# Hybrid trunk step: two experts at fixed places, one modulation batch loaded later, and the router weight applied where an expert tile leaves the banks

### What is the reference?

```python
def trunk(x, c, ...):
    cs = silu(c)
    for i in range(2):
        mod = cs @ w_mod[i] + b_mod[i]                      # w_mod[i]: 1024 x 6144
        sh1, sc1, g1, sh2, sc2, g2 = split(mod, 6)
        h = rmsnorm(x, norm_g[i, 0]) * (1 + sc1) + sh1
        mix = pool_mixer(h) if i == 0 else recurrent_block(h)   # layer 0, layer 1
        x = x + g1 * mix
        h2 = rmsnorm(x, norm_g[i, 1]) * (1 + sc2) + sh2
        x = x + g2 * moe(h2, ...)
    return rmsnorm(x, final_g), ...

def moe(t, ...):                                            # 16 experts, two for each row
    scores = softmax(t @ router_w)
    idx = top 2 of (scores + router_b) inside the best of 4 groups
    wts = scores[idx] / sum(scores[idx])
    # for each row: the sum over its two experts e of
    #   wts[e] * ((silu(t @ w_gate[e]) * (t @ w_up[e])) @ w_down[e])
```

### What does the change do?

- The first two experts get fixed places (three each) that are used first by the tiles, so their 12 pieces are loaded without the order; in layer 1 the loads go to slots that the recurrent block has given back. The other 14 are ranked by count as before. The tiles stay 11.
- `w_mod` batch 5 goes before batch 4; batch 4 is loaded behind the expert weights of layer 0 and multiplied after the scale of layer 1's first norm. The multiplication of batch 3 moves from the pool mixer to the routing.
- The router weights of an expert tile's rows are brought to its places by three bfloat16 parts and a matmul, and the prompt gate is spread over the partitions. A tile leaves its banks multiplied by both, on VectorE alone (before, ScalarE copied one half). The second pass adds two rows; its weighting and the prompt gate go.
- Squares and means for the norms are taken as the chunks of `xT` become ready. In the first norm they come before the modulation.
- `htok` and `x_row` have five buffers, not two. Semaphores are merged.

The core of the diff:

```diff
-    GROUP_CAPS = [4] * 3 + [3] * 6 + [2] * 7
-    GROUP_OF = [p for p, n in enumerate(GROUP_CAPS) for _ in range(n)]
+    FIXED = 2
+    RANKED = NE - FIXED
+    GROUP_CAPS = [4] * 3 + [3] * 5 + [2] * 5 + [1] + [3] * FIXED
+    PLACE_ORDER = [*range(RANKED, NE), *range(RANKED)]
+    GROUP_OF = [p for p in PLACE_ORDER for _ in range(GROUP_CAPS[p])]
...
+    MOD_ORDER = [0, 1, 2, 3, 5, 4]
+    AHEAD = 5 * SPB
...
+            def load_fixed(l, u):
+                p, part, h = u
+                x = SLOT[u]
+                if l == 0:
+                    sp.wait_ge(mod_used, MOD_LAST[x])
+                elif x < 2:
+                    sp.wait_ge(o_added, 2 * DC)
+                else:
+                    sp.wait_ge(lru_used, max(x // 2 + 1, 4 if x < 4 else 0))
+                load_piece(l, p - RANKED, 2 * part + h, piece[x], piece_loaded[x])
...
-            load_mod(1, range(NSL))
+            load_mod(range(NSL, AHEAD))
             load_moe(0)
             load_overflow(0)
+            load_mod(range(AHEAD, LATE_SPLIT))
             load_second(0)
+            load_mod(range(LATE_SPLIT, DEPTH * NSL))
             load_lru(0)
...
@@ pe, pool_mix
                 mod_turn(2)
-                mod(3)
-                mod_turn(3)
+                mean_pool(1)
@@ pe, moe
                 sample_logits(l)
+                if l == 0:
+                    mod(3)
...
                 if l == 0:
-                    mod(5)
-                    mod_turn(5)
+                    mod(4)
+                    mod_turn(4)
+                for c in range(DC):
+                    pe.matmul(bank[(3, 6)[c // 4]][:, c % 4 * P:(c % 4 + 1) * P],
+                              gateT[:, l, 1, c, 0:1].to_broadcast([P, P]), ident[:, :], start=True, stop=True)
+                pe.wait_ge(r["weights_in"], l + 1)
+                for i in range(2 * NT):
+                    w = TW[i % NT]
+                    last = pe.matmul(bank[2][:, 2 * NL:5 * NL], place_1h[0:w, i, :], weight_rows[0:w, i, :],
+                                     start=(i == 0), stop=(i == 2 * NT - 1))
@@ pe, second pass of layer 0
                     last.then_inc(r["y_turned"], 1)
+                    if j == NPT - 1:
+                        mean_tiles(2, [0])
+                mean_tiles(2, [1])
+                mean_tiles(2, [2, 3])
+                mean_samples(2)
@@ pe, order of the stages
-            mean(2)
+            spread_root(2)
+            pe.wait_ge(silu_c, 3)
+            mod(5)
             stage_end(pe, "pe")
             lru()
-            mean(3)
+            spread_root(3)
@@ act, moe and its second pass
-                        if j >= 2:
-                            act.wait_ge(x_rows_stored[j % 2], 16 * (j // 2))
...
-                    act.wait_ge(q["y_done"], n * 3 + 2)
-                    ys_free()
-                    act.copy(ys[b][:, 0:HALF], bank[2][:, :]).then_inc(q["ys_copied"], 1)
...
-                    act.activation(ysum_c[j % 2][0:w, :], yl[j][0][0:w, :], ACT.Copy,
-                                   scale=wts[0:w, 0, j:j + 1]).then_inc(r["y_scaled"], 1)
+                    act.activation(hT[:, :, j * P:(j + 1) * P], xT[:, :, j * P:(j + 1) * P], ACT.Square)...
@@ dve, list of places
+                tt(w_rest, weight, w_hi, ALU.subtract)
+                own(dve.tensor_copy(w_mid, w_rest))
+                tt(w_low, w_rest, w_mid, ALU.subtract)
+                for k, part in enumerate((w_hi, w_mid, w_low)):
+                    ins = dve.tensor_tensor(weight_rows[:, :, k * NL:(k + 1) * NL], reached[:, :, 0:NL], spread(part, NL), ALU.mult)
@@ dve, expert tile
-                    dve.tensor_copy(ys[b][:, HALF:D], bank[3][:, :]).then_inc(q["ys_copied"], 1)
+                    dve.tensor_scalar(ys[b], gate_b, info[:, 0, 1:2], info[:, 0, 2:3], ALU.mult, ALU.add
+                                      ).then_inc(q["gate_put"], 1)
+                    dve.wait_ge(q["gate_put"], n + 1)
+                    for h in range(2):
+                        dve.wait_ge(q["y_done"], n * 3 + 2 + h)
+                        part = slice(h * HALF, (h + 1) * HALF)
+                        dve.scalar_tensor_tensor(ys[b][:, part], bank[2 + h][:, :], info[:, 0, 0:1], ys[b][:, part],
+                                                 ALU.mult, ALU.mult).then_inc(q["ys_copied"], 1)
@@ dve, second passes
-                        for c in range(DC):
-                            ins = dve.scalar_tensor_tensor(xT[:, c, j * P:(j + 1) * P], bks[c // 4][:, c % 4, :],
-                                                           gateT[:, l, 1, c, 0:1], xT[:, c, j * P:(j + 1) * P],
-                                                           ALU.mult, ALU.add)
+                        dve.tensor_tensor(xT[:, :, j * P:(j + 1) * P], xT[:, :, j * P:(j + 1) * P], both_banks, ALU.add
+                                          ).then_inc(r["y_added"], 1)
...
-                        dve.tensor_tensor(y, y, gate_last[j][0:w, :], ALU.mult).then_inc(last_gated, 1)
+                        if j == NPT:
+                            tt(y, y, gate_last[0:w, :], ALU.mult)
```

More of the change, by code:

```diff
@@ L99, in hybrid_trunk_kernel @@
     SLOT = {u: x for x in range(XRING) for u in HELD[x]}
+    LATE_SLOTS = sorted(range(4, MRING), key=lambda x: LAST_USE[HELD[x][-1]])
+    MOD_SLOT = [u % MRING for u in range(AHEAD)] + LATE_SLOTS
+    LATE_SPLIT = AHEAD + sum(LAST_USE[HELD[x][-1]] <= LAST_USE[HELD[LATE_SLOTS[-1]][-1]] - 2 for x in LATE_SLOTS)
+    MOD_LAST = {MOD_SLOT[u]: u + 1 for u in range(AHEAD)}
+    assert len(MOD_SLOT) == DEPTH * NSL
     with ExitStack() as ctx:
@@ L349, in hybrid_trunk_kernel, with mod_loads @@
         ts = {n: sem(f"t_{n}") for n in TILE}
-        ov = [{n: sem(f"o{l}_{n}") for n in TILE + ["loaded"] if n not in ("gathered1", "scattered1")} for l in range(DEPTH)]
+        ov = [{n: sem(f"o{l}_{n}") for n in TILE + ["loaded", "info"] if n not in ("gathered1", "scattered1")} for l in range(DEPTH)]
         def loads_ahead(l, x):
             if l == 0:
-                return DEPTH * NSL // MRING if x < MRING else 0
-            return loads_ahead(0, x) + len(HELD[x]) + (1 if x < MRING and x % 2 == 0 else 0)
+                return MOD_SLOT[:AHEAD].count(x)
+            return MOD_SLOT.count(x) + len(HELD[x]) + (1 if x < MRING and x % 2 == 0 else 0)
+        def mod_loads(u):
+            x = MOD_SLOT[u]
+            return MOD_SLOT[:u + 1].count(x) + (len(HELD[x]) if u >= AHEAD else 0)
         block = ctx.enter_context(nc.Block())
@@ L429, in load_moe @@
                     p, part, h = u
+                    if p >= RANKED:
+                        load_fixed(l, u)
+                        continue
+                    if not expert:
+                        sp.wait_ge(rt[l]["order_ready"], l + 1)
                     x = SLOT[u]
@@ L590, in mean, with mean_part, mean_samples @@
                                          start=(c == squares[0]), stop=(c == squares[-1]))
                 last.then_inc(mean_ready, 1)
+                spread_root(n)
+            LAST_OWN = S - (CT - 1) * QT
+            def mean_part(n, q, c, start, stop):
+                w = QT if q < CT - 1 else LAST_OWN
+                pe.matmul(bank[MEAN_BANK[n]][q * QW:(q + 1) * QW, 0:w], mean_w[:, :], hT[:, c, q * QT:q * QT + w],
+                          start=start, stop=stop)
+            def mean_samples(n):
+                own_cols = LAST_OWN
+                pe.wait_ge(sq_dve, sum(SQ_BY_DVE[:n]) + 1)
+                for c in range(DC):
+                    last = pe.matmul(bank[MEAN_BANK[n]][(CT - 1) * QW:CT * QW, own_cols:QT], mean_w[:, :], hT[:, c, S:T],
+                                     start=(c == 0), stop=(c == DC - 1))
+                last.then_inc(mean_ready, 1)
@@ new lines, in mean_pool, with mean_tiles @@
+            def mean_pool(n):
+                chunks = [2 * g + m for g in GROUP_ORDER for m in range(2)]
+                pe.wait_ge(mixed_added, 6)
+                for i, c in enumerate(chunks):
+                    pe.wait_ge(sq_ready, sum(SQ_BY_ACT[:n]) + i + 1)
+                    for q in range(CT):
+                        mean_part(n, q, c, i == 0, i == DC - 1)
+                mean_samples(n)
+            def mean_tiles(n, qs):
+                pe.wait_ge(sq_ready, sum(SQ_BY_ACT[:n]) + min(qs[-1] + 2, NPT))
+                for c in range(DC):
+                    for q in qs:
+                        mean_part(n, q, c, c == 0, c == DC - 1)
@@ L592, in mean, with mean_lru, spread_root @@
+            def mean_lru(n):
+                tails_out = 10
+                for c in range(DC):
+                    pe.wait_ge(sq_ready, sum(SQ_BY_ACT[:n]) + max(tails_out, min(2 * c + 3, 2 * DC)))
+                    for q in range(CT):
+                        mean_part(n, q, c, c == 0, c == DC - 1)
+                mean_samples(n)
+            def spread_root(n):
                 pe.wait_ge(rstd_ready, n + 1)
@@ L790, in moe @@
                 if l == 0:
-                    mod(5)
```

(60 more changed lines are left out.)

313 lines of the change are left out of this document (175 added, 138 removed).

### What did one profiled run look like?

How to read it: one execution, slowest core, us unless ns; L and a number is a source line. 1 busy time by engine, 2 the same in 40 slices (tenths; PEclk the granted TensorE clock), 3 DMA queues, 4 the chain that set the end, 5 groups by cost and what they waited for, 6 DMA issues and landing times.

```text
span 1040.5 us, 14093 instructions
## 1 busy us (share of the span) xinstructions
PE 867.1 (83%) x5770; PEld 446.4 (43%) x5770; DVE 297.9 (29%) x672; ACT 199.0 (19%) x355; POOL 61.8 (6%) x142
## 2 busy tenths in 40 slices
PE   2778777999999998359999999964599999999930
PEld 0433433443333332248887888743244333333210
DVE  2494470110010110363320256065110110010018
ACT  1230511000110000231111851262110000010014
POOL 1000010000011000000000000000101000011000
PEclk9989688999999999659999999967599999999975
DMA  8999989999999999592020000017999999999983
GB/s 272 413 415 422 420 323 418 422 421 420 414 420 420 420 421 375 194 389 86 1 81 1 1 1 1 6 54 277 423 421 406 331 320 408 421 420 420 422 323 145
DMA packets 58834, 311.31 MB, mean 299 GB/s; under 512 B 8173, under 2 KB 11549, under 8 KB 28041
## 3 DMA queue, kind: packets, MB, share of 16 engines
q1 hardware_dynamic: 46416, 278.98, 66.3%
q0 software_dynamic: 6336, 17.83, 4.4%
q10 hardware_dynamic: 6017, 13.58, 3.6%
HBM read 294.68 MB, written 21.28 MB: 304 GB/s over the span
## 4 chain that ended last, share of the span: by engine, by line
PE 69%; DMA 12%; DVE 8%; ACT 3%; issue 1%; SPq 1%; ACTq 0%; PEldq 0%; POOLq 0%; POOL 0%; PEld 0%; DVEq 0%
PE banks L666 27%; PE banks L688 13%; PE banks L862 12%; DMA ring<-in_moe_w_down_dram 5%; PE banks L915 3%; PE banks L907 3%; PE banks L884 3%; PE banks L635 2%; DMA ring<-in_w_mod_dram 2%; ACT hT L989 2%; DMA work<-h_rows,toks 2%; PE banks L589 1%; DVE work L1206 1%; DMA work<-y_rows 1%; SPq L421 1%
## 5 line engine op out<-in xcount | busy, mean ns | idle before, releaser
L666 PE MATMUL banks<-ring,work 128*32 128x512 f32 (+1 forms) x1280 | 240.3, 594 | 2.7 <-DMA hT<-in_moe_w_up_dram 2.7
L688 PE MATMUL banks<-ring,work 128*32 128x512 f32 (+1 forms) x992 | 155.6, 593 | 4.4 <-DMA ring<-in_moe_w_down_dram 4.4
L862 PE MATMUL banks<-hT,ring 128*128 128x272 f32 x512 | 120.8, 398 | 7.4 <-ACTq L365 6.6
L666 PEld LDWEIGHTS banks<-ring,work 128*32 128x32 f32 (+1 forms) x1280 | 72.4, 118 | 115.8 <-issue 113.4
L666 PE MATMUL banks<-work 128*32 128x512 f32 (+1 forms) x592 | 113.6, 594 | 0.8 <-DMA work<-in_moe_w_up_dram 0.8
L862 PEld LDWEIGHTS banks<-hT,ring 128*128 128x128 f32 x512 | 98.5, 193 | 29.3 <-ACTq L365 6.8
L666 PE MATMUL banks<-hT,work 128*32 128x512 f32 (+1 forms) x368 | 92.2, 612 | 1.7 <-DVE work L1549 1.7
L688 PEld LDWEIGHTS banks<-ring,work 128*32 128x32 f32 (+1 forms) x992 | 50.9, 118 | 94.1 <-issue 92.0
L1566 DVE COPY work<-banks 128x512 f32<-128x512 f32 x22 | 15.2, 691 | 218.7 <-PE banks L688 218.7
L553 PE MATMUL banks<-ring,work 128*32 128x512 f32 x384 | 47.9, 638 | 19.4 <-DMA ring<-in_w_mod_dram 19.4
L1558 DVE TENSOR_TENSOR work<-work,banks 128x512 f32<-128x512 f32 x22 | 15.1, 687 | 143.8 <-PE banks L666 143.8
(11 more groups left out here) (256 smaller groups left out, 837.9 us busy)
## 6 DMA issues: line engine op xcount, KB each, us to landing
ring<-in_moe_w_down_dram SPq DMA_DIRECT2D x58, 1024.0 KB, 19.0
ring<-in_w_mod_dram SPq DMA_DIRECT2D x48, 1024.0 KB, 24.1
ring<-in_moe_w_up_dram SPq DMA_DIRECT2D x40, 1024.0 KB, 15.3
ring<-in_moe_w_gate_dram SPq DMA_DIRECT2D x36, 1024.0 KB, 15.4
work<-in_moe_w_up_dram SPq DMA_DIRECT2D x18, 1024.0 KB, 22.5
hT<-in_moe_w_gate_dram SPq DMA_DIRECT2D x14, 1024.0 KB, 16.2
work<-in_moe_w_gate_dram SPq DMA_DIRECT2D x14, 1024.0 KB, 17.9
hT<-in_moe_w_up_dram SPq DMA_DIRECT2D x6, 1024.0 KB, 14.1
```

Of the source, the lines that this page charges most:

```text
L666: last = pe.matmul(bank[part][c0:c0 + cn, :], xe[b][:, k, c0:c0 + cn], w[:, kk, :], start=(k == 0), stop=(k == DC - 1))
L688: last = pe.matmul(bank[2 + half][c0:c0 + cn, :], hidT[b][:, k, c0:c0 + cn], w[:, kk, half * HALF:(half + 1) * HALF], start=(k == 0), stop ...
L862: last = pe.matmul(bank[2 * (i % 2) + h][:, 0:H2], w[:, k, :], hT[:, k, h * H2:(h + 1) * H2], start=(k == 0), stop=(k == DC - 1))
```

### How long did it take before?

| what | value |
|---|---|
| time, median of 3 runs | 1042.67 us (1042.09 to 1043.49) |
| profiled execution | 1042.29 us, span 1040.5 us |
| TensorE (PE) busy | 867.1 us, 83% of the span |
| VectorE (DVE), ScalarE (ACT) busy | 297.9 us, 199.0 us |
| DMA | 311.31 MB, mean 299 GB/s |

### What did the forecast say?

DMA was taken as the limit up to 416 us, PE at 22.64 us a tile as the second and from 460 to 700 us. Gains 20 + 5 + 4 + 4 + 5 + 6 = 44 us gave 998 us, range 982 to 1013.

### Faster or slower?

Run time went down by 1.2%.

The changed kernel takes 1030.51 us (median of 4 runs, 1029.59 to 1033.34), beside 1043.08 us for the kernel before on the same chip: a ratio of 0.9878, 95% interval 0.9859 to 0.9897. The forecast was 998 us, with 982 to 1013 us as its range. It became faster by 12.6 us where 44 us were summed up.

A forecast was written before the change was run, and what follows sets the result against it.

The forecast's parts named there:

- layer 0's expert tiles were to start 16 us earlier: Ahead of layer 0's tiles: norm starts without its modulation batch, some 16 of 22.00 us gained; with less DMA, 20 us.
- the norm ahead of layer 0's routing waits 22.00 us: Before layer 0's routing: the norm waits 22.00 us for a modulation batch that it does not need.
- The 8.4 MB taken out of the full stretch: Up to 416 us, DMA full: a batch of 8.4 MB moved out, worth 20 us at 421 GB/s.
- Layer 1's tiles were to end 5 us sooner: Layer 1's tiles: fixed experts keep DMA ahead, PE sets the pace, last tile released some 5 us earlier.
- The second pass of layer 0 was to gain 4 us: Layer 0's second pass: smaller gated adds and overlapped squares and means, less the late batch's DMA share, gain 4 us.
- the late batch's share of DMA: Layer 0's second pass: the late batch shares DMA with it, a loss already counted within the 4 us gain.
- The final pass: Final pass: loses four gate multiplications of 1.24 us and a scale, gaining 6 us.
- The rest of layer 1's routing: Layer 1's routing: the 11.85 us wait for stored rows goes; about 7 left, less 2 for weight rows: 5 us.
- The recurrent block with the next norm: Ahead of layer 1's second norm: the same overlap of squares and means gains 4 us.
- The doubled eviction on VectorE: Expert tiles: doubled eviction is off the path, since the next tile's comes 22 us later; no cost.

The follow-up runs named there:

- the mended start: Changed kernel with mixer weights loaded at the start, batch 2 ahead of the mixer's third group, batches 3 and fifth in TensorE's routing waits: 1015.58 us.

### Why was the prediction wrong?

**The main cause: layer 0's expert tiles were to start 16 us earlier and started 1.85 us later.** The forecast drew 20 of its 44 us from this start and from 8.4 MB less to load; the stretch up to these tiles and the tiles together lost 1.35 us, which makes 21.4 of the 32.4 us by which the trace missed the forecast's sum. The stretch that the change was to shorten did shorten: from the pool mixer's last add to the router's matmul 6.72 us passed instead of 22.28, 15.6 us less. Two things in the order of work ahead of the tiles took it back. The mixer ended 9.2 us later, a term that the forecast put at nothing: the change issues the mixer's weights 4.4 us later than before, behind the first norm, while TensorE came to them 6.3 us sooner, so it stood 10.51 us for them, and its next matmuls ran at a granted clock of 0.50, where the mixer before ran at full clock. And modulation batch 3, moved from ahead of the norm, stood 8.32 us ahead of the routing's transposes, where the forecast took off 6 us. With 15.6 us gained and 9.2 and 8.3 us lost the transposes came 2.1 us later than before, and the first tile 1.85 us later. With the mixer's weights loaded at the start, batch 2 back in its old place in the mixer and the other two batches moved into waits of TensorE, the tiles started at 145.66 us, 18.0 us earlier, and the kernel took 1015.58 us instead of 1030.51.

Two smaller points belong to it. Batch 2 ran 13.6 us later than before, behind a late mixer and one more of its groups; this new place cost about 2 us by itself (with the mixer's weights loaded early, the mixer took 29.07 us with batch 2 there and 26.87 us with it in its old place). The batch between the list of places and the first tile, 8.93 us long, cost the start little: the kernel before had one there too, and 13.20 us passed there before, 13.75 us with the change and 13.18 us with that batch moved away.

**What was misread.** The forecast said that the norm ahead of layer 0's routing waits 22.00 us for a modulation batch that it does not need. It took this from a piece of DMA in the chain of waits, from 81.94 to 103.94 us. That is the flight of a transfer, during which VectorE went on with the mixer's work until 96.7 us. Its wait, the one that the change could remove, was 10.23 us, most of it batch 3's own multiplication, which then came back ahead of the transposes. The stretch shrank by 15.6 us, where the forecast had 22.00: beside the 10.23 us, the other 5.3 go with the squares and means now taken while the mixer runs, which the forecast did not count there (read from the timelines; no run has them alone). And the forecast looked only at what leaves the stretch, not at what would be the next to arrive: the mixer's weights took 26.5 us to land in the kernel before too, and TensorE came to them just as they landed, so any earlier arrival had to wait.

**The 8.4 MB taken out of the full stretch gave no time in this order of work.** The forecast counted 20 us of DMA at 421 GB/s. But the ring slots came free later, since the batch that held them was multiplied only after the list: the queue of weight loads stood 26.2 us for them, and DMA ran at 187 GB/s from 110 to 120 us and 207 GB/s from 150 to 160 us, where the kernel before had 421 and 423. Layer 0's tiles then took 259.25 us, as before (259.75). With the mended start DMA ran at 371 and 416 GB/s in these two windows. The transfer time saved went into a queue that stood still.

**Layer 1's tiles were to end 5 us sooner relative to their start; they took 3.36 us longer.** The forecast held them to TensorE's pace of 22.64 us a tile and to DMA kept ahead by two experts loaded early. Some 1.5 us of this lie in the pace: with the fixed experts ahead, the early tiles hold several experts instead of one and come 22.64 us apart instead of 21.96. Another 2.1 us lie at the end: from the last tile's transposes to the last scatter 46.25 us passed instead of 44.13, and TensorE's waits for expert weights in layer 1 were 5.5 us instead of 3.6. The small experts come last, as they did before, two or more new ones in a tile; the 18 slots fill while the large ones run (301 to 316 GB/s), and then the last tiles starve at 420 GB/s. That the prefetch of two experts only fills the slots sooner is argued from these windows. With large and small experts alternating, TensorE's waits for expert weights in both layers fell from 10.6 to 2.5 us, layer 1's tiles became 5.9 us shorter and the kernel took 1019.69 us.

**The second pass of layer 0 was to gain 4 us and lost 2.96.** The forecast took a loss for the late batch's share of DMA off its gain from smaller adds. The adds did shrink (2.07 us a tile to 1.21 us). But the last scatter landed 8.5 us after its issue instead of 3.2, behind five pieces of the late batch, and TensorE's wait for the first summed rows grew from 12.88 to 16.86 us. The multiplication of that batch, 7.07 us ahead of the recurrent block, is not the loss: it fills a place where TensorE waited 6.62 us before. With the late batch held back until the rows were issued, the scatter landed in 3.2 us and the wait for the rows fell to 12.02 us, but the recurrent weights came late and the kernel took 1034.55 us: the forecast's sharing of DMA was the right mechanism, sized too small.

**What held.** The final pass gained 6.16 us (forecast 6). The rest of layer 1's routing gained 8.08 (5): five buffers removed the wait for stored rows, and TensorE's waits at that place fell from 11.4 to 2.3 us. The recurrent block with the next norm gained 5.03 (4), of which 3.11 lie behind the block, where squares and means overlap; the 1.92 us inside the block are not explained. The doubled eviction on VectorE cost nothing that shows: tiles of several experts still come 22.64 us apart.

With the mended start, the alternating sizes and the held-back batch together the kernel took 1007.39 us; the two larger parts add within their intervals, and no run came to the 998 us forecast.

### What carries over to other kernels?

A DMA piece in the chain of waits is a flight time, not an engine's wait (here 22.00 us of flight over 10.23 us of wait): what removing it gives is the idle time in the timeline of the engine that waits, up to the next thing that it needs. When work moves on an in-order engine, list what now stands in front of it and behind it, which slots it frees later, and which load will be the next to come too late. And where weights stream through few slots, put the units with little work per byte between those with much, not at the end; here that took the waits for expert weights from 10.6 to 2.5 us.

### What did the runs show of the hardware that was not expected?

The mixer's weights, 1 MB on a second queue, took 26.2 us to land while the first queue kept DMA full, about as long as a 1 MB piece of that queue itself (23.8 us in the median, with many others ahead of it); the second queue was no fast lane. The Trainium skill, "DMA: Bandwidth & Descriptors", section "Queues, rings and completion order", says that each DMA engine takes turns between the queues it has work for, a packet at a time. The mixer's rows are 1 KB long and those of the modulation 8 KB; if packets hold as many rows on both sides, the load has a ninth of 420 GB/s, which is 47 GB/s and 22 us, an estimate by that page, near the 26.2 us measured. That the row length is the cause, no run here shows, and the estimate is not the whole: issued at 17.7 us, behind the router's small loads on the same queue, the same 1 MB took 48.5 us.

The last scatter of layer 0, on a third queue, landed 8.5 us after its issue behind five weight pieces and 3.2 us after it with none of them in flight.
